# TensorE's order within a place: the row sums ahead of the other units instead of behind them

## The chip, the core and the metric

The kernel runs on one core of a Trainium2 chip. The metric is the device time of one execution in microseconds (us). Engines are named as the profile names them: PE is TensorE (matmuls), PEld its weight loads, DVE is VectorE, ACT is ScalarE, POOL is GpSimd and SP is SyncE. A line such as L828 is a line of the kernel.

## The reference, cut to what matters

One inference step of a one-layer decoder: a mixer block (pooling branch, gated recurrence branch, merge, output projection), then a retrieval block, then a last norm. The change touches the order of work around the retrieval:

```python
def one_block(xb):                                   # xb: rows of tokens, 1024 wide
    q = (xb @ w_q).reshape(PEER_BLOCK, 8, 2, 128)
    s = jnp.einsum('nhpd,hpkd->nhpk', q, keys)
    top_s, top_i = lax.top_k(s, 16)
    ...                                              # the best 16 pairs of keys of each of 8 heads
    idx = jnp.take_along_axis(cand_idx, best_j, axis=-1)
    gsm = jax.nn.softmax(best_s, axis=-1)
    act = jax.nn.gelu(jnp.einsum('nd,nhkd->nhk', xb, expert_u[idx]))
    wts = gsm * act
    return jnp.einsum('nhk,nhkd->nd', wts, expert_v[idx])
```

So each of 576 tokens (64 of the sample batch, 512 of the prompt) gathers 128 rows of `expert_u` and 128 of `expert_v`, 1024 wide, in float32: a dot product with the first, a weighted sum of the second.

## The kernel before

**Tiles and groups.** Tokens go through the mixer in two groups of columns: group 0 (64 sample tokens and 128 of the prompt) and group 1 (384 of the prompt). For the retrieval they are cut into five tiles, 0 and 1 out of group 0, 2 to 4 out of group 1. A tile has 128 partitions. One gather brings a *row*: for each of the 128 partitions one expert's 2048 numbers (u and v side by side), 1 MB in all, into one of eight buffers of `uv_rows`. There are 576 rows, taken in 288 *pairs*.

**A pair's way.** POOL issues the two gathers (`fetch`, L639) as soon as the buffer's row of four pairs before has been used up. DVE makes the dot product (L1428), ACT the weight (L995, L997). A pair then goes on in one of three modes, fixed by `mode(p)` at L46: in mode *lone* ACT multiplies each row by its weight (L1003) and PE adds each of the two rows to `v_sum` by eight transposes (`sum_pair`, L828); in *pair*, *open* and *close* DVE adds rows to one another first (L1439), and PE sums one row of two or of four. A row's buffer is free when PE's sum (semaphore `summed`) or DVE's addition (`added`) is through with it. Pairs 9 to 16 and 47 to 57 are *pair*, 58 to 81 *open* or *close*, and the other 245 are *lone*.

**Places.** From pair 0 on every pair has a *place* in one hand-made list, `SCHEDULE`, which all engines follow, each picking out what is its own. Beside its pair a place has other *units*: products of the mixer for group 1 (`xb`, `u`, `yb`, `mg`, `ba`, `bb`, `out` and the queries `q`, each one bank of PSUM and sixteen matmul records at L740, with 512 KB of weights that SP loads into one of three slots), small products (`rgig` L754, `mix` L767, `tok` L790, the key scores `keytop` L804 and L808), a norm (`norm`, L714), and units that only DVE or ACT has. PE makes a unit in its place; DVE and ACT read what it made in the next place, behind that place's pair. That is what `staggered` lays out, at L225:

```python
s += between(n, 0) + [("read",) + u for u in before] + [("make",) + u for u in units] + between(n, 1)
```

`between` is `around` (L270): what stands at the head of a place and what at its end. Up to place 82 nearly every place has a product of PE, from 83 to 117 most have, and behind that a few `keytop` (124, 136, 153, ... 249) are all.

**Waits on PE.** `sum_pair` waits for ACT's scaled row (or DVE's sum). A product waits for its weights, for its bank of PSUM (six are used in turn) and for its input. PE works in the list's order, so whatever stands behind a waiting instruction waits with it. SP loads weights in the list's order too: a load waits until the product that last used its slot is done, and a load that has to wait holds up those behind it.

Of the kernel before, what the change touches and what calls it, by code (L numbers as in the profile page):

```python
# [45 lines left out]
def mode(p):  # L46

    if FOURS[0] <= p < FOURS[1]:
        return ("open", "close")[(p - FOURS[0]) % 2]
    return "pair" if p in PAIRS else "lone"  # L50
# [55 lines left out]
def norm_units(g, which):  # L106

    return [(kind, g, which) for kind in ("norm", "scale0", "scale1", "shift0", "shift1")]
# [10 lines left out]
def unit_of(name):  # L119

    kind = name.rstrip("0123456789")
    number = name[len(kind):]
    if kind in ("scale", "shift"):
        kind, number = kind + number[0], number[1:]
    return kind, 1, int(number)


def mixer_units(g):

    units = []  # L130
    if g == 0:
        for c in range(8):
            units += [("xb", g, c), ("conv", g, c)]
        units += [("yb", g, 0), ("yb", g, 1)] + [("rgig", g, q) for q in range(4)]
        for r in range(2):
            units += [("rates", g, r)] + [("yb", g, c) for c in ((2, 3, 4), (5, 6, 7))[r]] + [("lru", g, 2 * r), ("lru", g, 2 * r + 1)]
        for q in range(4):
            units += [("u", g, 2 * q), ("u", g, 2 * q + 1), ("pool", g, q)]
        units += [("mg", g, c) for c in range(8)]
        units += [("mix", g, q) for q in range(4)]  # L140
    else:
        units += [("xb", g, c) for c in range(8)] + [("u", g, c) for c in range(6)]
    if g:
        return units
    units += [("mg", g, c) for c in range(8, 16)]
    units += [(k, g, c) for k in ("ba", "bb") for c in range(8)]
    for c in range(8):
        units += [("out", g, c), ("square", g, 1 + c)]
    return units + norm_units(g, 1)


def query_units(g):

    return [("q", g, c) for c in range(16)]


def choice_units(t, y):

    return [(kind, t, y) for kind in ("keytop", "keyrest", "pairtop", "pairrest", "number", "index")]
# [30 lines left out]
def pack(units, places, first):  # L190

    at = {unit: n for n, place in enumerate(places) for unit in place}
    n, left = first, list(RATE)
    for unit in units:
        earliest = max([n] + [at[u] + gap for u, gap in before(unit) if u in at])
        while True:
            fits = all(not c or left[e] - sum(LOADS[u[0]][e] for u in places[n]) >= c - DEBT[e] for e, c in enumerate(LOADS[unit[0]]))
            if n >= earliest and fits and not crowded(places, n, unit):
                break
            left = [RATE[e] + min(SAVED[e], left[e] - sum(LOADS[u[0]][e] for u in places[n])) for e in range(3)]  # L200
            n += 1
        places[n].append(unit)
        at[unit] = n
    return n


def lay(units, places, *at):

    for unit, n in zip(units, at):
        places[n].append(unit)  # L210


def deal(units, places, first, last):

    for n, unit in enumerate(units):
        places[first + n * (last - first) // len(units)].append(unit)


def staggered(places, between):


    s, before = [], []
    for n, units in enumerate(places):
        assert sum(len(products_of(u)) for u in units) <= NBANK
        s += between(n, 0) + [("read",) + u for u in before] + [("make",) + u for u in units] + between(n, 1)  # L225
        before = units
    return s + [("read",) + u for u in before]


def schedule():  # L230

    norm, *scale = norm_units(0, 0)
    start = [[("quad", 0, 0)], [("square", 0, 0)], [norm], [scale[0]], [("quad", 0, 1)], [("modT", 0, 0)], [scale[1]], [scale[2]], [scale[3]]]
    later = {7: [("quad", 0, 2)], 17: [("quad", 0, 3), ("modT", 0, 1)], 27: [("quad", 0, 4), ("modT", 0, 2)]}
    for n, unit in enumerate(mixer_units(0)):
        start.append([unit] + {"scale1": [("quad", 0, 5)]}.get(unit[0], []))
        start += [[u] for u in later.get(n, [])]

    queries = query_units(0)
    key, *rest = choice_units(0, 0)  # L240
    start += [[u] for u in queries[:4] + [("tok", 0, 0), key, queries[4], rest[0], rest[1], queries[5], rest[2], rest[3], queries[6], rest[4], queries[7], ("modT", 0, 3)]]
    s = staggered(start, lambda n, after: [])

    pairs = [(t, j) for t in range(TILES) for j in range(PAIRS_OF[t])]
    places = [[] for _ in pairs]
    lay([("tok", 1, 0)] + queries[8:], places, 0, 0, 1, 1, 2, 2, 3, 3, 4)
    lay([("square", 1, 0)] + norm_units(1, 0), places, 3, 4, 5, 6, 6, 7)
    lay(choice_units(0, 1), places, 0, 0, 1, 2, 2, 3)
    lay(choice_units(0, 2), places, 5, 6, 7, 8, 8, 9)
    lay(choice_units(0, 3), places, 10, 11, 12, 13, 13, 14)  # L250
    for y in range(4):
        lay(choice_units(1, y)[:2], places, 16 + 2 * y, 17 + 2 * y)
    lay(choice_units(1, 0)[2:], places, 25, 26, 27, 28)
    lay(choice_units(1, 1)[2:], places, 31, 33, 34, 37)
    lay(choice_units(1, 2)[2:], places, 47, 49, 51, 53)
    lay(choice_units(1, 3)[2:], places, 55, 57, 59, 61)

    pack(mixer_units(1), places, 8)
    for n, names in BY_PLACE.items():
        places[n] += [unit_of(name) for name in names.split()]  # L260
    queries = query_units(1)
    lay(choice_units(2, 0), places, 87, 88, 89, 90, 91, 92)
    lay([("tok", t, 0) for t in (2, 3, 4)], places, 87, 88, 90)
    for n, unit in enumerate(queries[8:]):
        places[PAIR0[2] + 3 * n].append(unit)
    assert True
    for t, first, last in ((2, PAIR0[2], PAIR0[3] - 22), (3, PAIR0[3] - 24, PAIR0[4] - 20), (4, PAIR0[4] - 20, PAIR0[4] + 40)):
        deal([u for y in range(4) for u in choice_units(t, y) if (t, y) != (2, 0)], places, first, last)

    def around(n, after):  # L270
        t, j = pairs[n]
        if after:
            return [("sum", "pair", t, j)]
        late = 26 if t == 1 else 1
        closing = [("both", "final", t - 1, 0)] * (t > 0 and j == 0) + [("both", "final", t - 1, j - late + 1)] * (t > 0 and late <= j < late + 3)
        return [("pair", "pair", t, j)] + closing

    s += staggered(places, around)
    t = TILES - 1
    s += [("both", "final", t, stage) for stage in (0, 1, 2, 3)]  # L280
    return s
# [1316 lines left out]
```

## Time and profile before

| | |
|---|---|
| median of 3 runs | 1887.1 us (1886.61 to 1889.54) |
| the profiled execution, its own time | 1889.55 us |
| its span, first to last instruction | 1887.7 us |
| mean granted TensorE clock | 0.837 |
| busy: PE, DVE, ACT, POOL | 1460.1, 1244.3, 1093.2, 703.7 us |
| moved by DMA | 730.15 MB, 387 GB/s over the span |

The first 267 us are the mixer of group 0 and the first queries; no row is gathered in them. From there on rows are gathered without a break until the end. PE's clock has two levels, 1.2 and 2.4 GHz; a granted share of 0.5 in a stretch is the lower one. In the views below a record ends as PE's pipeline is modelled, so records that follow one another can overlap a little.

### The profile page before, as it was taken

How to read it: one execution, taken by the hardware profiler on the slowest of the kernel's cores; microseconds unless marked ns; L12 is line 12 of the kernel's file. 1: busy time of each engine (PE TensorE's matmuls, PEld its weight loads, DVE VectorE, ACT ScalarE, POOL GpSimd, SP SyncE). 2: the span in 40 equal slices, each digit the busy share in tenths (PEclk: the TensorE clock that was granted, in tenths of full speed). 3: DMA queues.
4: the chain of work that ended last, by engine and by line, in shares of the span. 5: the costliest groups of instructions: out<-in, count | busy, mean ns of one | idle time of the engine just before them, and what ended most of it. 6: DMA issues, size and time to landing. Idle time of an engine off the chain costs nothing.

```text
span 1887.7 us, 21495 instructions
## 1 busy us (share of the span) xinstructions
PE 1460.1 (77%) x7596; PEld 1159.3 (61%) x7596; DVE 1244.3 (66%) x2846; ACT 1093.2 (58%) x2079; POOL 703.7 (37%) x582
## 2 busy tenths in 40 slices
PE   5899988999999999889776666566666566666676
PEld 4799977667666555566565555455555456555555
DVE  3550247978888788757766676776666677666544
ACT  2511037646895432366666676676767667667665
POOL 0000023333334345434444455444444444345562
PEclk8999988999999999979998676776766776666766
DMA  9876559999999999999999999999999999999995
GB/s 387 341 269 212 200 211 417 417 394 365 418 385 409 418 413 419 418 359 415 420 419 421 420 421 421 421 419 420 417 421 417 421 416 405 420 422 421 420 421 218
DMA packets 121307, 730.15 MB, mean 387 GB/s; under 512 B 13552, under 2 KB 18160, under 8 KB 44784
## 3 DMA queue, kind: packets, MB, share of 16 engines
q0 software_dynamic: 82944, 604.02, 77.6%
q1 hardware_dynamic: 37104, 123.70, 17.2%
q8 instruction: 60, 0.98, 0.2%
q10 hardware_dynamic: 1152, 1.07, 0.2%
q14 instruction: 47, 0.39, 0.1%
HBM read 725.68 MB, written 3.06 MB: 386 GB/s over the span
## 4 chain that ended last, share of the span: by engine, by line
DMA 38%; PE 37%; DVE 12%; ACT 7%; issue 2%; POOL 2%; SPq 0%; DVEq 0%; POOLq 0%; ACTq 0%
DMA t_uv_rows<-in_expert_uv,t_arena 31%; PE bank L740 25%; PE v_sum L828 10%; DMA t_uv_rows<-in_expert_uv,t_idx 5%; DVE t_uv_rows L1428 5%; ACT t_uv_rows L1003 4%; POOL t_uv_rows L639 2%; DMA t_weights<-in_w_in 1%; ACT t_wts L997 1%; DMA t_uv_rows<-in_w_ada 1%; DVE t_uv_rows L1439 1%; PE bank L767 1%; ACT t_gelus L995 1%; PE bank L690 1%; ACT L995 0%
## 5 line engine op out<-in xcount | busy, mean ns | idle before, releaser
L828 PE MATMUL v_sum<-t_ident,t_uv_rows 128*128 128x128 f32 x4168 | 721.0, 338 | 373.4 <-ACT t_uv_rows L1003 353.3
L828 PEld LDWEIGHTS v_sum<-t_ident,t_uv_rows 128*128 128x128 f32 x4168 | 618.7, 176 | 488.5 <-ACT t_uv_rows L1003 441.4
L1428 DVE CUSTOM_DVE_ANT_0 t_uv_rows<-t_uv_rows,t_arena 128x1024 f32<-128x1024 f32 x384 | 468.3, 1226 | 324.1 <-DMA t_uv_rows<-in_expert_uv,t_arena 317.7
L639 POOL DMA_INDIRECT t_uv_rows<-in_expert_uv,t_arena x384 | 463.0, 1206 | 521.1 <-PE v_sum L828 478.6
L1003 ACT ACTIVATE t_uv_rows<-t_uv_rows,t_wts 128x1024 f32<-128x1024 f32 x521 | 598.6, 1149 | 17.0
L740 PE MATMUL bank<-t_arena,t_weights 128*128 128x384 f32 (+1 forms) x1536 | 482.2, 470 | 17.0 <-ACT t_arena L901 8.3
L639 POOL DMA_INDIRECT t_uv_rows<-in_expert_uv,t_idx x192 | 240.1, 1250 | 630.9 <-DVEq L1417 267.6
L740 PEld LDWEIGHTS bank<-t_arena,t_weights 128*128 128x128 f32 x1536 | 287.9, 196 | 176.9 <-issue 20.6
L995 ACT ACTIVATE t_gelus<-t_dots 128x1 f32<-128x1 f32 x576 | 114.0, 198 | 463.6 <-DVE t_dots L1428 462.3
L1428 DVE CUSTOM_DVE_ANT_0 t_uv_rows<-t_uv_rows,t_tok 128x1024 f32<-128x1024 f32 x192 | 230.2, 1223 | 70.6 <-DMA t_uv_rows<-in_expert_uv,t_idx 67.7
L740 PE MATMUL bank<-t_arena,t_uv_rows 128*128 128x192 f32 x1024 | 171.8, 331 | 3.5 <-DVEq L1179 2.6
L740 PEld LDWEIGHTS bank<-t_arena,t_uv_rows 128*128 128x128 f32 x1024 | 170.6, 194 | 4.6 <-issue 4.6
L997 ACT ACTIVATE t_wts<-t_gelus,t_arena 128x1 f32<-128x1 f32 x384 | 113.1, 295 | 12.4
L1439 DVE SCALAR_TENSOR_TENSOR t_uv_rows<-t_uv_rows,t_wts 128x1024 f32<-128x1024 f32 x55 | 70.6, 1283 | 12.9 <-ACT t_wts L997 11.2
L997 ACT ACTIVATE t_wts<-t_gelus,t_gsm 128x1 f32<-128x1 f32 x192 | 56.6, 295 | 6.2
L1308 DVE SCALAR_TENSOR_TENSOR t_arena<-t_arena,bank 128x192 f32<-128x192 f32 (+1 forms) x16 | 7.3, 454 | 65.4 <-PE bank L740 65.2
L1428 DVE DVE_READ_ACCUMULATOR2_ANT t_dots<- 128x1 f32 x576 | 47.3, 82 | 0.0
L931 ACT ACTIVATE t_arena<-bank,t_vecs 128x192 f32<-128x192 f32 (+1 forms) x32 | 16.0, 498 | 52.9 <-PE bank L740 52.8
L888 ACT ACTIVATE t_arena<-t_tok 128x192 f32<-128x192 f32 x16 | 5.1, 358 | 65.0 <-DVE t_tok L1319 61.4
L690 PE MATMUL bank<-t_uv_rows,t_silu_c 128*32 128x256 f32 x384 | 25.2, 418 | 17.5 <-DMA t_uv_rows<-in_w_ada 17.5
L995 ACT ACT_TABLE_LOAD x27 | 34.6, 1283 | 0.5
L690 PEld LDWEIGHTS bank<-t_uv_rows,t_silu_c 128*32 128x32 f32 x384 | 13.3, 119 | 27.3 <-issue 21.4
(195 smaller groups left out, 853.4 us busy)
## 6 DMA issues: line engine op xcount, KB each, us to landing
t_uv_rows<-in_w_ada SPq DMA_DIRECT2D x20, 1024.0 KB, 7.2
t_uv_rows<-in_w_in SPq DMA_DIRECT2D x20, 1024.0 KB, 9.8
t_weights<-in_w_in SPq DMA_DIRECT2D x40, 512.0 KB, 8.6
t_weights<-in_w_q SPq DMA_DIRECT2D x32, 512.0 KB, 7.8
t_uv_rows<-in_expert_uv,t_arena POOLq DMA_INDIRECT x384, 14.6
t_tok<-in_keys_t SPq DMA_DIRECT2D x20, 256.0 KB
t_uv_rows<-in_w_ada SPq DMA_DIRECT2D x8, 512.0 KB, 16.3
t_uv_rows<-in_w_branch_a SPq DMA_DIRECT2D x4, 1024.0 KB, 4.8
```

The costliest lines, as they stand in the source:

```text
L639: pool.indirect_dma_start(out=row(r), out_offset=None, in_=A["expert_uv"], in_offset=bass.IndirectOffsetOnAxis(ap=idx_of(t)[:, n:n + 1], a ...
L690: ins = nc.tensor.matmul(bank[32 * q:32 * q + 32, 0:WB], silu_c[:, k, :], four[q][:, k, :], start=k == 0, stop=k == KT - 1, tile_position= ...
L740: ins = nc.tensor.matmul(bank[:, 0:n], w[:, k, :], src[:, k, :], start=k == 0, stop=k == KT - 1)
L767: ins = nc.tensor.matmul(bank[:, 0:n], w[:, k, j * P:(j + 1) * P], pooled[:, 2 * q + k, :], start=k == 0, stop=k == 1)
L828: ins = nc.tensor.matmul(v_sum[:, k * P:(k + 1) * P], v[:, k * P:(k + 1) * P], ident[:, :], is_transpose=True, start=r == of_tile[0] and k ...
L931: nc.scalar.activation(dst, bank[:, 0:n], ACT.Tanh, scale=0.5, bias=vec(("b_gate_a", "b_gate_b")[c // 8])[:, c % 8:c % 8 + 1]).then_inc(ta ...
L995: nc.scalar.activation(gelus[:, col(r)], dots[:, col(r)], ACT.Gelu_apprx_tanh).then_inc(gelu_done, 1)
L997: nc.scalar.activation(wts[:, col(r)], gelus[:, col(r)], ACT.Copy, scale=gsm_of(t)[:, n:n + 1]).then_inc(weight_done, 1)
L1003: nc.scalar.activation(v, v, ACT.Copy, scale=wts[:, col(r)]).then_inc(scaled_done, 1)
L1308: V.scalar_tensor_tensor(out=ga[:, c, :], in0=ga[:, c, :], scalar=1.0, in1=bank[:, 0:n], op0=ALU.add, op1=ALU.mult).then_inc(taken[kind], 1)
L1428: V.tensor_tensor_reduce(out=u, in0=u, in1=h2_rows(t), scale=1.0, scalar=0.0, op0=ALU.mult, op1=ALU.add, accum_out=dots[:, col(r)]).then_i ...
L1439: V.scalar_tensor_tensor(out=v, in0=v, scalar=wts[:, col(r + 1)], in1=row(r)[:, D:], op0=ALU.mult, op1=ALU.add).then_inc(added, 1)
```

## The change

In a place whose pair is *lone*, `sum` is moved from the end of the place to its head, behind `pair` and what closes the tile before. In the other two modes it stays at the end.

```diff
     def around(n, after):
         t, j = pairs[n]
+        total = [("sum", "pair", t, j)]
         if after:
-            return [("sum", "pair", t, j)]
+            return [] if mode(n) == "lone" else total
         late = 26 if t == 1 else 1
         closing = [("both", "final", t - 1, 0)] * (t > 0 and j == 0) + [("both", "final", t - 1, j - late + 1)] * (t > 0 and late <= j < late + 3)
-        return [("pair", "pair", t, j)] + closing
+        return [("pair", "pair", t, j)] + closing + (total if mode(n) == "lone" else [])
```

Of a *lone* place's `sum` only PE has work: DVE's part of `sum` (L1481 to L1486) is empty in that mode, ACT and POOL pass it by. So DVE, ACT, POOL and SP have the same instructions in the same order as before, and PE the same instructions in another order: in the 64 *lone* places that have a product of PE (0 to 5, 8, 17 to 43, 45, 83 to 91, 93, 94 and eighteen up to 249) the products now stand behind the two rows' sums.

## Rows read from the trace of the kernel before

**Rows 1.** The page's 40 equal slices of the span: what DMA moved in each.

```profile
GB/s 387 341 269 212 200 211 417 417 394 365 418 385 409 418 413 419 418 359 415 420 419 421 420 421 421 421 419 420 417 421 417 421 416 405 420 422 421 420 421 218
```

**Rows 2.** The page's DMA queues (packets, MB, share), then issues (KB each, us to landing).

```profile
q0 software_dynamic: 82944, 604.02, 77.6%
...
t_weights<-in_w_in SPq DMA_DIRECT2D x40, 512.0 KB, 8.6
```

**Rows 3.** Stretches: length, busy PE, PEld, DVE, ACT, POOL, clock, DMA share, GB/s.

```profile
270.00:340.00 70.00, 54.36 (x310) 46.62 (x309) 46.71 (x114) 47.84 (x92) 24.55 (x22) 0.85 1.02 418
...
400.00:460.00 60.00, 60.00 (x288) 41.89 (x287) 45.83 (x145) 30.09 (x60) 17.72 (x17) 0.99 0.95 359
460.00:520.00 60.00, 57.19 (x275) 39.52 (x274) 53.85 (x112) 50.93 (x87) 22.34 (x20) 1.00 1.01 416
520.00:580.00 60.00, 60.00 (x283) 41.42 (x282) 48.69 (x78) 51.71 (x90) 21.46 (x19) 1.00 0.98 386
580.00:820.00 240.00, 217.64 (x817) 136.60 (x816) 201.31 (x317) 94.98 (x223) 108.07 (x76) 0.96 1.02 418
820.00:860.00 40.00, 40.00 (x217) 29.47 (x216) 19.97 (x62) 25.52 (x50) 13.52 (x13) 0.98 0.90 343
```

**Rows 4.** Timeline of PE, places 82 to 83: start, length, instruction, idle before.

```profile
806.70 3.67 PE L828 MATMUL v_sum<-t_ident,t_uv_rows 128*128 128x128 f32 x16 [0.92 <-ACT t_uv_rows L1003]
815.66 8.32 PE L740 MATMUL bank<-t_arena,t_weights 128*128 128x384 f32 x16 [5.29 <-ACT t_arena L901]
823.82 1.91 PE L828 MATMUL v_sum<-t_ident,t_uv_rows 128*128 128x128 f32 x16
```

**Rows 5.** Timelines of ACT and then of POOL in the same stretch.

```profile
813.77 1.15 ACT L1003 ACTIVATE t_uv_rows<-t_uv_rows,t_wts 128x1024 f32<-128x1024 f32 x1
...
811.42 0.95 POOL L639 DMA_INDIRECT t_uv_rows<-in_expert_uv,t_idx  x1 [0.30 <-issue]
825.13 0.97 POOL L639 DMA_INDIRECT t_uv_rows<-in_expert_uv,t_idx  x1 [12.75 <-PE v_sum L828]
```

**Rows 6.** Timeline of PE, places 17 to 19.

```profile
385.36 5.33 PE L740 MATMUL bank<-t_arena,t_weights 128*128 128x384 f32 x16
...
397.16 7.12 PE L740 MATMUL bank<-t_arena,t_weights 128*128 128x384 f32 x16 [2.63 <-DMA t_weights<-in_w_in]
404.12 1.91 PE L828 MATMUL v_sum<-t_ident,t_uv_rows 128*128 128x128 f32 x16
405.86 5.33 PE L740 MATMUL bank<-t_arena,t_weights 128*128 128x384 f32 x16
411.03 1.91 PE L828 MATMUL v_sum<-t_ident,t_uv_rows 128*128 128x128 f32 x16
```

**Rows 7.** Timelines of ACT and then of POOL in the same stretch.

```profile
391.65 1.15 ACT L1003 ACTIVATE t_uv_rows<-t_uv_rows,t_wts 128x1024 f32<-128x1024 f32 x1
...
393.07 1.56 POOL L639 DMA_INDIRECT t_uv_rows<-in_expert_uv,t_idx  x1 [0.30 <-issue]
405.43 1.57 POOL L639 DMA_INDIRECT t_uv_rows<-in_expert_uv,t_idx  x1 [10.79 <-PE v_sum L828]
```

**Rows 8.** Timeline of PE, place 0, and the last query of place 4.

```profile
268.00 1.04 PE L790 MATMUL bank<-t_ident,t_arena 128*128 128x128 f32 x8
268.87 2.77 PE L740 MATMUL bank<-t_arena,t_weights 128*128 128x192 f32 x16
271.57 0.67 PE L808 MATMUL bank<-t_tok,t_arena 128*64 128x128 f32 x8
277.20 1.97 PE L828 MATMUL v_sum<-t_ident,t_uv_rows 128*128 128x128 f32 x8 [4.97 <-ACT t_uv_rows L1003]
...
306.74 2.77 PE L740 MATMUL bank<-t_arena,t_weights 128*128 128x192 f32 x16
```

**Rows 9.** Timeline of PE, place 34, where the sum waits for ACT.

```profile
503.55 2.81 PE L754 MATMUL bank<-t_arena,t_tok 128*128 128x384 f32 x8
508.66 1.09 PE L828 MATMUL v_sum<-t_ident,t_uv_rows 128*128 128x128 f32 x8 [2.30 <-ACT t_uv_rows L1003]
```

## The prediction

> **What bounds the kernel now.** I read the page's slices first, then stretches of the trace, then the timelines of PE, ACT and POOL where the stretches show a dip. From 267 us on DMA is the bound: slices 7 to 39 hold 417 to 422 GB/s but for a few [rows 1], and the long stretches between move 416 to 418 [rows 3]. A row is 604.02 MB / 576 = 1.05 MB [rows 2], which takes 2.5 us at 418 GB/s, a pair 5.0; a product's 512 KB of weights take 1.25. So an engine's time counts only where it leaves DMA without a transfer to do. Three stretches show that [rows 3]. From 400 to 460 us DMA moves 359 GB/s, which leaves 60 x (1 - 359/418) = 8.5 us unused; from 520 to 580, 386, that is 4.6; from 820 to 860, 343, that is 7.2. That is 20.3 us in all, and no order of PE's work can give more. In all three PE is busy for the whole stretch (60.00, 60.00, 40.00).
>
> Why DMA stands still there: a buffer comes free at PE's sum, and the sum stands behind a product. At 815.66 PE begins a product that waited 5.29 us for its input, and the sum of place 83 follows at 823.82 [rows 4]; ACT had that pair's second row scaled at 813.77 + 1.15 = 814.9, and POOL issues nothing from 811.42 to 825.13, 12.75 us of which it waits for that sum [rows 5]. At 397.16 a product begins that waited 2.63 us for weights, and the sum behind it runs at 404.12 [rows 6]; the rows were scaled at 392.8, and POOL waited 10.79 us [rows 7].
>
> **The change part by part.** No instruction is added or removed, and only PE's order differs. DVE, ACT, POOL and SP keep theirs, but wait for PE at other times. Where PE is the bound, a place costs 411.03 - 404.12 = 6.91 us: 411.03 - 405.86 = 5.17 for the product and 405.86 - 404.12 = 1.74 for the sums [rows 6]. Moving the sums ahead gives two things: every sum is done one product (5.2 us) earlier, and every product one pair of sums (1.7 us) later. PE's total does not change. Four stretches differ.
>
> *Places 82 to 94 (806 to 885 us): gain.* Place 83's sum no longer waits for the product: it can start at 814.9 less one row, about 813.4, and at the lower clock, where a place's two rows took 3.67 us [rows 4], it ends at about 817.2 instead of 825.6. It uses PE's wait, so the product that began at 815.66 loses 1.5 us at most. Its rows' successors are issued at 815.6 and 817.5 instead of 825.1 and later, before DMA's last transfer in hand ends. From there each of places 84 to 88 frees its buffers up to 6.9 us earlier, a product and a pair of sums, and less where small units stand between. PE needs 6.91 us a place against DMA's 5.0 + 1.25 = 6.25, so DMA runs dry again by 0.66 us a place over the two or three places before the products end. Of 7.2 us unused I take back 6.0. The bounds are 7.2 (all) and 3.0 (ACT's scale, which follows the read of the product before, holds the later sums).
>
> *Places 0 to 8 (267 to 345 us): loss.* Before place 0's rows have come PE makes 1.04 + 2.77 + 0.67 us of units, end to end 268.00 to 272.24, and then idles 4.97 us for ACT [rows 8]. Now these 4.2 us stand behind the wait and the sum. In the next places PE is nearly full, so they are not won back. The last query of place 4 begins 4.2 us later for that, 1.9 for the place's sums that now go first, and about 1.2 for weights whose loads start later, since a load waits for its slot's product: 7.3 in all, 314 instead of 306.74. The norm behind it gates DVE's next dot products and the input of the first product of group 1, so PE's products go on 7.3 us late. Bounds: 6.1 (no wait for weights) and 11.5 (all the moved units at the lower clock, 4.2 more). What this costs DMA is less: DMA is full there (418 [rows 3]) and a 512 KB load, 1.25 us of transfer, lands after 8.6 [rows 2], so some 7 us of transfers stand queued. The sums up to place 4 come no later than before; those of 5 to 8 come 3 to 7 us later. I take 3.0 us of unused DMA, between 0 and 7.3, nearer to the queue that covers it.
>
> *Places 17 to 46 (385 to 583 us): gain, most of it on paper.* PE is the bound here, so a sum that comes one product earlier fills DMA's holes early, and DMA then waits for PE later: by the last *lone* place, which has no product, sum and products stand where they did. What remains: at place 18 the sums (1.74) fit into the 2.63 us wait for weights [rows 6], and with less idle time the product behind it should not take 7.12 but nearer 5.33, so PE is 3.0 us less late, 7.3 - 3.0 = 4.3. The sums of places 19 to 45 come 5.2 + 1.7 - 6.0 = about 0.9 us earlier than before, since the products are some 6 us late. So the rows of places 47 to 50 are issued at times from 0.9 earlier to 4.3 later, with an emptier queue. I have the last of these land about 1 us earlier than before, so DMA's loss of 3.0 at the start turns into a lead of 1.0: a gain of 4.0. The bounds are 9 (the first hole filled, nothing given back) and 0. One stall could be added: at place 34 PE waits 2.30 us for ACT [rows 9], and there the sums now have one product less to wait behind; I price it at nothing, since PE comes to that place late from the start and so finds ACT done, and at 5.2, a whole product, if that is wrong.
>
> *Places 47 to 81 (583 to 806 us).* These modes keep their order. PE comes in 4.3 us late, but is busy only 217.64 of 240 us [rows 3], and 22 us of waits take that up; for the places until they do I add 1.0 us of DMA (0 to 3).
>
> *Places 95 to 287.* DMA is full [rows 1] and PE idle between sums; the products there move into PE's free time. Nothing.
>
> Sum: 3.0 - 4.0 + 1.0 - 6.0 = -6.0 us. The profiled execution took 1889.55 us, 2.45 above the median 1887.1, so the forecast is 1883.5 for it and 1881 for the median.
>
> **A rule that speaks against the change.** PE's product after the 5.29 us wait took 8.32 us and the one after 2.63 us took 7.12, against 5.33 for one without a wait [rows 4, 6]; after 2.30 us idle at place 34 the clock stayed up (1.00 in that stretch [rows 3]). The Trainium skill, page "TensorE: Matmul & The Clock Gate", section "Loop structure matters more than you think", says that a loop which waits for data ahead of each burst of matmuls lets PE go cold, so that the burst runs at the lower clock. By that rule the change, which puts the wait for rows ahead of the products, would lose what the trace prices at 1.8 to 3.0 us a product.
>
> **The rivals.**
> *The late start carries through (slower).* For it: PE is busy all of 400 to 460 and 520 to 580, so nothing there wins time back. If the queue at 320 to 350 us runs dry, PE's 7.3 us become DMA's in full, the stall at place 34 adds 5.2, and the last part gives only 3.0: 1889.55 + 7.3 + 5.2 - 3.0 = 1899.0, or 1896.6 for the median; with the 6.0 of my last part 1893.6. It decides if place 8's first product of group 1 ends later than about 350 us and DMA shows a dip before 360. Against it: DMA was full there with a queue.
> *The holes only move (same).* PE's 6.91 a place is more than DMA's 6.25, so each filled hole reopens behind; only 3.0 of the last part stays, the rest is nought: 1886.5, 1884.1 for the median. For it: the totals of PE are unchanged.
> *The start costs nothing (faster still).* The queue covers it, the first two holes give 5 and the third 7.2: 1877.4, 1874.9 for the median.
> *The cold products.* If four products of 17 to 46 begin cold, 4 x 3.0 = 12 us more on PE, of which the waits from 583 to 806 take up what they can, say half: 1889.6, 1887.1 for the median.
>
> **How the numbers follow.** Forecast 0.47, late start 0.15, holes move 0.18, start for nothing 0.15, cold products 0.05. A measurement of this kernel tells 0.2% (3.8 us) from no change: faster is below 1883.3, slower above 1890.9. The forecast's own range, 1877 to 1885, lies to 0.40 below that bound and 0.07 above it. Faster: 0.40 + 0.15 = 0.55. Same: 0.07 + 0.18 + 0.05 = 0.30. Slower: 0.15. The range 1873 to 1891 takes in all but the late start and some of the far ends.
>
> **What would show it.** In the changed kernel's trace POOL's gap of 12.75 us before 825 should be gone, with the sum that frees it near 813 to 817 and 820 to 860 above 400 GB/s. The stretch 400 to 460 should be nearer 418 and some later one before 583 lower. The last query of place 4 should begin near 314 and the first stretch to 360 lose up to 3 us of transfer. I am wrong if DMA has a new dip before 400 of more than 5 us, or if 820 to 860 keeps its dip.

## The result: 0.5% slower, not faster

The changed kernel took 1897.39 us (median of 12 runs, 1891.6 to 1899.81), beside 1889.33 us for the kernel before in the same comparison. The ratio is 1.0047 (95% interval 1.0038 to 1.0056), so about 9 us slower. The forecast was 1881 with a range to 1891: both the sign and the range were missed. Lines of the changed kernel are one higher than before (sums L829, products L741, dot products L1429, scaling L1004, gathers L640), and those of the experiments one higher again. The profiled execution has a span of 1897.1 us, 9.4 more than before, and a clock of 0.834.

Stretches of the changed kernel (length, busy PE, PEld, DVE, ACT, POOL, granted clock, DMA share, GB/s), to be laid beside [rows 3]:

```profile
270.00:340.00 70.00, 51.74 (x305) 46.13 (x306) 42.76 (x100) 43.68 (x83) 25.03 (x22) 0.82 1.01 414
340.00:400.00 60.00, 59.73 (x253) 39.36 (x253) 51.58 (x137) 33.95 (x71) 20.28 (x20) 0.98 0.96 377
400.00:460.00 60.00, 58.53 (x286) 40.99 (x285) 47.16 (x157) 28.83 (x57) 16.26 (x16) 1.00 1.01 412
460.00:520.00 60.00, 56.99 (x274) 40.33 (x273) 57.67 (x122) 54.58 (x95) 24.33 (x20) 0.97 0.98 389
520.00:580.00 60.00, 59.44 (x272) 40.03 (x271) 48.04 (x80) 46.09 (x79) 22.33 (x17) 1.00 0.98 383
580.00:820.00 240.00, 221.88 (x844) 140.61 (x843) 198.41 (x313) 96.07 (x227) 110.33 (x78) 0.97 1.01 413
820.00:860.00 40.00, 36.95 (x187) 27.45 (x186) 19.79 (x57) 26.50 (x52) 12.78 (x12) 0.93 1.00 401
860.00:900.00 40.00, 35.88 (x177) 26.46 (x176) 26.47 (x60) 26.72 (x51) 14.89 (x13) 0.94 1.00 398
900.00:940.00 40.00, 30.46 (x156) 23.74 (x157) 29.08 (x84) 24.05 (x45) 14.57 (x12) 0.83 0.89 330
940.00:1060.00 120.00, 91.72 (x494) 70.30 (x492) 79.46 (x191) 82.64 (x151) 57.39 (x49) 0.88 1.01 419
```

The same view of the kernel before, for the three stretches that [rows 3] leave out:

```profile
340.00:400.00 60.00, 56.43 (x245) 37.09 (x244) 54.10 (x147) 33.12 (x68) 22.44 (x20) 0.99 1.02 417
...
860.00:900.00 40.00, 36.74 (x192) 26.68 (x191) 28.35 (x68) 27.27 (x51) 16.98 (x14) 0.96 1.02 419
900.00:940.00 40.00, 29.01 (x167) 21.53 (x166) 28.17 (x78) 28.02 (x50) 18.89 (x17) 0.96 1.02 419
```

DMA time left unused is the length times (1 - rate / 419). Before against after:

| stretch | before | after | difference | the prediction's term |
|---|---|---|---|---|
| 270 to 400 | 0.5 | 6.8 | +6.3 | places 0 to 8, +3.0 |
| 400 to 460 | 8.6 | 1.0 | -7.6 | places 17 to 46, -4.0, |
| 460 to 820 | 5.7 | 12.9 | +7.2 | and 47 to 81, +1.0 |
| 820 to 860 | 7.3 | 1.7 | -5.6 | places 82 to 94, -6.0 |
| 860 to 940 | 0.0 | 10.5 | +10.5 | places 95 to 287, nothing |

The sum is +10.8, near the span's +9.4 (1 GB/s of rounding is 0.6 us in 240). From 940 us on both move 419 or 420 GB/s. The gain at 820 came as forecast, the one at 400 came and was given back, the start lost twice what was forecast, and a hole opened at 860 to 940 us, where the prediction had nothing. PE is not full in that hole: 30.46 of 40 us. What makes it stand is a wait.

**The hole at 900 us.** Timelines of the changed kernel, first PE, then DVE (start, length, instruction, idle before):

```profile
882.19 3.57 PE L829 MATMUL v_sum<-t_ident,t_uv_rows 128*128 128x128 f32 x16 [3.40 <-ACT t_uv_rows L1004]
885.59 5.33 PE L741 MATMUL bank<-t_arena,t_weights 128*128 128x384 f32 x16
...
892.50 5.33 PE L741 MATMUL bank<-t_arena,t_weights 128*128 128x384 f32 x16
897.66 1.91 PE L829 MATMUL v_sum<-t_ident,t_uv_rows 128*128 128x128 f32 x16
901.89 3.06 PE L829 MATMUL v_sum<-t_ident,t_uv_rows 128*128 128x128 f32 x16 [2.31 <-DVEq L1463]
904.74 5.95 PE L741 MATMUL bank<-t_arena,t_weights 128*128 128x384 f32 x16
910.53 1.05 PE L805 MATMUL bank<-t_tok,t_arena 128*128 128x128 f32 x8
```

```profile
899.61 2.16 DVE L1456 SCALAR_TENSOR_TENSOR t_tok<-v_sum,t_mod_t,t_tok 128x128 f32<-128x128 f32 x8 [7.57 <-PE v_sum L829]
...
911.62 0.89 DVE L1344 MAX8 t_choice<-bank 128x8 f32<-128x128 f32 x4 [7.18 <-PE bank L805]
...
915.08 1.23 DVE L1429 CUSTOM_DVE_ANT_0 t_uv_rows<-t_uv_rows,t_arena 128x1024 f32<-128x1024 f32 x1 [0.19 <-DVE t_choice L1346]
```

And of the kernel before, PE and then DVE in the same places:

```profile
871.95 5.33 PE L740 MATMUL bank<-t_arena,t_weights 128*128 128x384 f32 x16
...
878.86 5.33 PE L740 MATMUL bank<-t_arena,t_weights 128*128 128x384 f32 x16
...
889.16 1.38 PE L828 MATMUL v_sum<-t_ident,t_uv_rows 128*128 128x128 f32 x8 [2.01 <-ACT t_uv_rows L1003]
890.34 6.76 PE L740 MATMUL bank<-t_arena,t_weights 128*128 128x384 f32 x16
896.94 1.05 PE L804 MATMUL bank<-t_tok,t_arena 128*128 128x128 f32 x8
```

```profile
893.54 2.15 DVE L1455 SCALAR_TENSOR_TENSOR t_tok<-v_sum,t_mod_t,t_tok 128x128 f32<-128x128 f32 x8
```

Place 95 is tile 1's last pair, place 96 tile 2's first. At place 96 DVE reads the finished `v_sum` (L1456), and at place 97 the scores of the `keytop` of place 96 (L1344). Read the two kernels as a chain. Before, PE makes the products of places 93 and 94 at 871.95 and 878.86, each ahead of its place's sum, and place 95's sum is done at 890.5. The product of place 96 then runs from 890.34, ahead of its sum, while DVE reads `v_sum` at 893.54 without a wait, and `keytop` is done at 898.0. After, the products of 93 and 94 stand behind their places' sums. Place 93's sum waits 3.40 us for a scaled row (882.19), so these products begin at 885.59 and 892.50, 13.6 us later than before (9.8 of them brought along from place 91), and place 95's sum, which comes behind place 94's product in both kernels, at 897.66. DVE waits 7.57 us for that sum, and PE then waits 2.31 us for DVE's read, since place 96's sum overwrites `v_sum`. Only behind that sum come place 96's product and `keytop`, and DVE waits 7.18 us more. The dot products of pair 98, whose second row landed at 902.2 us, stand behind that wait and begin at 915.08. The rows lie in their buffers, POOL has none to fill, and DMA runs dry. Each engine's order is fixed, so one late unit of PE holds up rows that have nothing to do with it.

**The start.** PE of the changed kernel, to be laid beside [rows 8] (first line) and the place where the modes change, with POOL's line behind it:

```profile
276.21 1.97 PE L829 MATMUL v_sum<-t_ident,t_uv_rows 128*128 128x128 f32 x8 [8.95 <-ACT t_uv_rows L1004]
...
312.00 2.87 PE L741 MATMUL bank<-t_arena,t_weights 128*128 128x192 f32 x16 [0.65 <-DMA t_weights<-in_w_q]
...
339.78 1.97 PE L829 MATMUL v_sum<-t_ident,t_uv_rows 128*128 128x128 f32 x8 [0.51 <-ACT t_uv_rows L1004]
341.55 11.11 PE L741 MATMUL bank<-t_arena,t_weights 128*128 128x384 f32 x32
352.49 1.04 PE L829 MATMUL v_sum<-t_ident,t_uv_rows 128*128 128x128 f32 x8
```

```profile
353.80 1.04 POOL L640 DMA_INDIRECT t_uv_rows<-in_expert_uv,t_idx  x1 [6.29 <-PE v_sum L829]
```

The same place of the kernel before:

```profile
331.75 3.59 PE L740 MATMUL bank<-t_arena,t_weights 128*128 128x384 f32 x8
336.12 2.85 PE L740 MATMUL bank<-t_arena,t_weights 128*128 128x384 f32 x8 [0.78 <-ACT t_arena L901]
338.80 1.91 PE L828 MATMUL v_sum<-t_ident,t_uv_rows 128*128 128x128 f32 x16
340.55 5.33 PE L740 MATMUL bank<-t_arena,t_weights 128*128 128x384 f32 x16
345.71 1.04 PE L828 MATMUL v_sum<-t_ident,t_uv_rows 128*128 128x128 f32 x8
```

PE's first wait is 8.95 us, not 4.97, since the units that filled it stand behind it. Place 4's last query begins at 312.00, not 306.74. And there is a *seam*: place 8 (*lone*) has its product behind its sum, place 9 (*pair*) still ahead of it, so two products stand in one piece of 11.11 us (x32) between the sums of 8 and 9. Place 9's sum comes at 352.49 where it was 345.71, and POOL waits 6.29 us for it.

The late query also reaches the rows through DVE. The norm's product (L715) stands behind it on PE, and on DVE the read of the norm stands ahead of the dot products of pair 6. DVE's line after, then before:

```profile
320.06 0.56 DVE L1155 TENSOR_SCALAR t_arena<-bank 128x384 f32<-128x384 f32 x1 [11.82 <-PE bank L715]
```

```profile
314.70 0.56 DVE L1154 TENSOR_SCALAR t_arena<-bank 128x384 f32<-128x384 f32 x1 [3.10 <-PE bank L714]
```

DVE stands for 11.82 us and not 3.10, and pair 6's dot products begin 6.3 us later, counted from POOL's first gather.

**The gain at place 83.** PE and then POOL of the changed kernel, beside [rows 4, 5]:

```profile
818.49 3.67 PE L829 MATMUL v_sum<-t_ident,t_uv_rows 128*128 128x128 f32 x16 [2.99 <-ACT t_uv_rows L1004]
821.96 6.37 PE L741 MATMUL bank<-t_arena,t_weights 128*128 128x384 f32 x16
```

```profile
820.74 1.00 POOL L640 DMA_INDIRECT t_uv_rows<-in_expert_uv,t_idx  x1 [3.24 <-PE v_sum L829]
```

The sum fills part of PE's wait, the product behind it takes 6.37 us and not 8.32, and POOL's gap of 12.75 us is one of 3.24.

### The profile page after: what moved, and what is told of

Read it like the earlier page. It is cut to its first block, busy times and chain, and to the rows that moved or that the text cites. A ratio compares the mean times of both kernels' runs of the same rounds, so it can differ in the third digit from the quotient of the medians.

```text
span 1897.1 us, 21495 instructions
## 1 busy us (share of the span) xinstructions
PE 1465.4 (77%) x7596; PEld 1164.0 (61%) x7596; DVE 1242.7 (66%) x2846; ACT 1091.3 (58%) x2079; POOL 708.0 (37%) x582
## 4 chain that ended last, share of the span: by engine, by line
PE 35%; DMA 34%; DVE 16%; ACT 10%; issue 3%; POOL 2%; SPq 0%; DVEq 0%; POOLq 0%; ACTq 0%
DMA t_uv_rows<-in_expert_uv,t_arena 29%; PE bank L741 23%; PE v_sum L829 9%; DVE t_uv_rows L1429 6%; ACT t_uv_rows L1004 5%; DMA t_uv_rows<-in_expert_uv,t_idx 2%; POOL t_uv_rows L640 2%; ACT t_wts L998 1%; DVE t_uv_rows L1440 1%; DMA t_uv_rows<-in_w_ada 1%; DMA t_weights<-in_w_q 1%; PE bank L768 1%; DVE t_arena L1214 1%; ACT t_gelus L996 1%; ACT L996 1%
## 5 line engine op out<-in xcount | busy, mean ns | idle before, releaser
L829 PE MATMUL v_sum<-t_ident,t_uv_rows 128*128 128x128 f32 x4168 | 734.4, 342 | 387.4 <-ACT t_uv_rows L1004 366.1
L829 PEld LDWEIGHTS v_sum<-t_ident,t_uv_rows 128*128 128x128 f32 x4168 | 629.4, 178 | 506.0 <-ACT t_uv_rows L1004 457.9
L1429 DVE CUSTOM_DVE_ANT_0 t_uv_rows<-t_uv_rows,t_arena 128x1024 f32<-128x1024 f32 x384 | 467.8, 1226 | 318.9 <-DMA t_uv_rows<-in_expert_uv,t_arena 312.9
L640 POOL DMA_INDIRECT t_uv_rows<-in_expert_uv,t_arena x384 | 465.4, 1212 | 525.8 <-PE v_sum L829 481.8
L1004 ACT ACTIVATE t_uv_rows<-t_uv_rows,t_wts 128x1024 f32<-128x1024 f32 x521 | 598.5, 1149 | 17.0
L741 PE MATMUL bank<-t_arena,t_weights 128*128 128x384 f32 (+1 forms) x1536 | 478.3, 468 | 8.3 <-issue 2.9
L640 POOL DMA_INDIRECT t_uv_rows<-in_expert_uv,t_idx x192 | 241.9, 1260 | 631.2 <-DVEq L1418 274.1
L741 PEld LDWEIGHTS bank<-t_arena,t_weights 128*128 128x128 f32 x1536 | 286.9, 195 | 166.1 <-issue 11.6
L1429 DVE CUSTOM_DVE_ANT_0 t_uv_rows<-t_uv_rows,t_tok 128x1024 f32<-128x1024 f32 x192 | 228.7, 1221 | 46.0 <-DMA t_uv_rows<-in_expert_uv,t_idx 43.1
L741 PE MATMUL bank<-t_arena,t_uv_rows 128*128 128x192 f32 x1024 | 171.3, 331 | 3.5 <-DVEq L1180 2.7
L741 PEld LDWEIGHTS bank<-t_arena,t_uv_rows 128*128 128x128 f32 x1024 | 170.0, 193 | 4.6 <-issue 4.6
L1440 DVE SCALAR_TENSOR_TENSOR t_uv_rows<-t_uv_rows,t_wts 128x1024 f32<-128x1024 f32 x55 | 70.5, 1282 | 20.2 <-ACT t_wts L998 19.1
L934 ACT ACTIVATE t_arena<-bank 128x192 f32<-128x192 f32 (+1 forms) x32 | 12.9, 408 | 63.4 <-PE bank L741 63.4
L1429 DVE DVE_READ_ACCUMULATOR2_ANT t_dots<- 128x1 f32 x576 | 47.2, 82 | 0.0
```

Source lines behind the costliest of these rows:

```text
L640: pool.indirect_dma_start(out=row(r), out_offset=None, in_=A["expert_uv"], in_offset=bass.IndirectOffsetOnAxis(ap=idx_of(t)[:, n:n + 1], a ...
L741: ins = nc.tensor.matmul(bank[:, 0:n], w[:, k, :], src[:, k, :], start=k == 0, stop=k == KT - 1)
L829: ins = nc.tensor.matmul(v_sum[:, k * P:(k + 1) * P], v[:, k * P:(k + 1) * P], ident[:, :], is_transpose=True, start=r == of_tile[0] and k ...
L1004: nc.scalar.activation(v, v, ACT.Copy, scale=wts[:, col(r)]).then_inc(scaled_done, 1)
L1429: V.tensor_tensor_reduce(out=u, in0=u, in1=h2_rows(t), scale=1.0, scalar=0.0, op0=ALU.mult, op1=ALU.add, accum_out=dots[:, col(r)]).then_i ...
L1440: V.scalar_tensor_tensor(out=v, in0=v, scalar=wts[:, col(r + 1)], in1=row(r)[:, D:], op0=ALU.mult, op1=ALU.add).then_inc(added, 1)
```

## The experiments

Each kernel is the changed one with a list of the *lone* places in which the sum goes ahead; in the others it stays behind. The edit is the same in all, and only the list differs:

```diff
+AHEAD = range(0, 9)
-            return [] if mode(n) == "lone" else total
+            return [] if n in AHEAD else total
-        return [("pair", "pair", t, j)] + closing + (total if mode(n) == "lone" else [])
+        return [("pair", "pair", t, j)] + closing + (total if n in AHEAD else [])
```

Ratios are to the kernel before, run beside them, with 95% intervals; 0.001 is 1.9 us. Below only the list is given.

### Where the time goes: the four parts by themselves

```diff
+AHEAD = range(0, 9)
```

> Sums ahead only in places 0 to 8, all other places as before. Theory A (the loss has two seats, the start and the places from 89 on, and the sums of places 83 to 88 are a gain): 5 to 7 us slower than before, since in the changed kernel's trace DMA had moved 5.7 us less by 400 us. Theory B (the loss is spread over the mixer's places 17 to 46, where every product is one pair of sums later): within 1 us of before. Theory C (products that stand behind a wait start at the lower clock, from 900 us on above all): 1 to 2 us slower.

1.0039 (1.0027 to 1.0051), +7.4 us: a little over theory A.

```diff
+AHEAD = range(17, 47)
```

> Sums ahead only in places 17 to 46. Theory A: within 3 us of before, a lead of DMA by 460 us that is given back by 630. Theory B: 6 to 10 us slower. Theory C: 1 to 3 us slower.

0.9985 (0.9975 to 0.9995), -2.8 us: theory A. Stretches 400 to 460 and 520 to 580 move 405 and 380 GB/s, where they moved 359 and 386 [rows 3].

```diff
+AHEAD = range(83, 89)
```

> Sums ahead only in places 83 to 88. Theory A: 4.5 to 6.5 us faster than before, the dip of DMA between 820 and 860 gone and no new one. Theory B: the same gain. Theory C: 0 to 3 us faster, as the first product there starts after a wait in both kernels.

0.9978 (0.9969 to 0.9987), -4.2 us, a little short of theory A; 820 to 860 move 410 GB/s, and nothing is lost behind.

```diff
+AHEAD = range(89, 288)
```

> Sums ahead only in places 89 to 249. Theory A: 8 to 11 us slower than before, with DMA's new dip between 900 and 940 us, made by DVE's two waits for PE (for the last sum of the tile before and for the key scores). Theory B: within 1 us of before. Theory C: 3 to 5 us slower, and the products themselves, not the waits, are longer.

1.0013 (1.0004 to 1.0022), +2.5 us: none of the three theories, and far less than theory A expected, though the two waits of DVE are there (4.0 and 7.2 us). The four parts add up to +7.4 - 2.8 - 4.2 + 2.5 = +2.9 us, and the whole costs about 9. So some 6 us arise only together; the five intervals leave that figure uncertain by about 4 us.

### The hole at 900: which places, and why it costs more in the whole

```diff
+AHEAD = [p for p in range(288) if p not in (*range(9, 17), *range(47, 82)) and not 89 <= p <= 104]
```

> The sums go ahead of the units in every single-row place but 89 to 104, where they stay behind. Theory A (the loss of 850 to 940 us is made where the sum ahead pushes the products of places 94 and 96 behind it): no dip there, so the time is that of the start, the mixer and places 83 to 88 together, +7.4 - 2.8 - 4.2 = +0.4 us of the kernel before, ratio 1.000 (0.998 to 1.002), and 900 to 940 us at 410 GB/s or more. Theory B (the loss is made by all places after 88 alike, or by the late start of everything): the time stays within 3 us of the change as made, ratio 1.003 to 1.006, and a dip somewhere after 850.

0.9996 (0.9987 to 1.0005), and 420 GB/s from 900 to 940. Theory A holds: without places 89 to 104 the parts do add up (+0.4 expected). These sixteen places cost (1.0047 - 0.9996) x 1887 = 9.6 us of the whole.

```diff
+AHEAD = [p for p in range(288) if p not in (*range(9, 17), *range(47, 82)) and p not in (94, 96)]
```

> As the change, but for two places, 94 and 96, whose sum stays behind the place's other units. Theory A1 (two waits of DVE make the dip: for the last query of place 94, which the final of tile 1 reads, and for the key unit of place 96, which place 97 reads, each standing behind a sum): the dip of 900 to 940 is mostly gone, DMA is at most 5 us behind the kernel before at 950 us, not 10, ratio 1.001 to 1.003. Rival B1 (ACT's wait of 3 to 4 us for every product of 89 to 104, some fourteen of them, makes it): two places of fourteen change little, ratio 1.004 to 1.005, and the dip stays.

1.0030 (1.0018 to 1.0041), at the end of theory A1's range: a third of the 9 us gone. (Theory A1 words the first wait loosely: DVE waits for place 95's sum, which stands behind place 94's query.) DVE's wait for `keytop` fell from 7.2 to 1.2 us, the other rose to 8.3, and the dip moved ahead instead of going. A stretch and then PE of this kernel:

```profile
860.00:900.00 40.00, 36.31 (x177) 26.26 (x176) 26.18 (x63) 26.32 (x49) 15.50 (x13) 0.96 0.92 356
```

```profile
883.54 10.49 PE L742 MATMUL bank<-t_arena,t_weights 128*128 128x384 f32 x32
```

The experiment made a seam of its own: place 93's product behind its sum and place 94's ahead of its own stand in one piece of 10.49 us. So it doesn't tell the two waits apart. The next but one undoes both together, without such a seam.

```diff
+AHEAD = range(83, 105)
```

> Sums ahead in places 83 to 104 alone: the places that gain by themselves (83 to 88, -4.2 us) and the next sixteen, which with all places behind them cost +2.5 us by themselves. Theory A (over places 88 to 108 the chain of PE, ACT and DVE, not DMA, sets the pace once the sums are ahead: from DVE's second dot product of place 88 to that of place 108 it took 110.4 us with places 89 to 249 changed and 112.0 in the change as made, against 106.1 before and 101.7 with 83 to 88 alone, so rows that landed earlier for the sake of places 83 to 88 only lie in their buffers and that gain is lost): 110 us or more there again, and +2 to +4 us of the kernel before, ratio 1.001 to 1.002. Rival B (the parts add up, and what the whole loses beyond their sum comes from the late start): -4.2 + 2.5 = -1.7 us, ratio 0.9991, and 106 us or less in that stretch.

1.0019 (1.0004 to 1.0035), +3.6 us: theory A, and not the -1.7 of the sum of parts. (The figures in this expectation and in the next run from the second dot product of place 89, not 88, to that of place 108.) That stretch took 111.8 us; before it was 106.2, with 83 to 88 alone 101.8, with 89 to 249 alone 110.4 and in the change 112.0. DVE's waits (us in total, times, longest), then the last stretch:

```profile
DVE t_tok L1457 <- PE v_sum L830: 8.5, 1, 8.5
DVE t_choice L1345 <- PE bank L806: 7.2, 1, 7.2
```

```profile
900.00:940.00 40.00, 31.84 (x162) 23.80 (x162) 26.15 (x75) 25.04 (x45) 15.63 (x14) 0.86 0.91 340
```

So most of the interaction (3.6 + 1.7 = 5.3 of the 6 us) sits here and has little to do with the start. DMA's lead from place 83 to 88 is a stock of rows in buffers; to turn it into time the engines must run faster than DMA behind it (101.8 us). With the sums ahead the chain through PE, ACT and DVE sets the pace at 110 to 112 us, and the lead is lost, on top of what the chain costs by itself.

```diff
+AHEAD = [p for p in range(288) if p not in (*range(9, 17), *range(47, 82)) and not 93 <= p <= 96]
```

> As the change, but places 93 to 96 keep the sum behind. Theory A (the seat is where tile 2 begins: DVE stops there for the sum of place 95 and the key unit of place 96, with rows landed behind it): both of DVE's waits are below 2 us, the time from the second dot product of place 88 to that of place 108 falls from 112 to 103 us or less, ratio 1.000 to 1.001. Rival (every one of places 89 to 104 adds its share, by ACT's wait for the product): 4 of 11 products undone, ratio 1.003 to 1.0045, and still a dip below 380 GB/s somewhere from 860 to 940 us.

1.0004 (0.9995 to 1.0012): theory A. Four places undone win back 1.0047 - 1.0004 = 0.0043, 8 of the 9.6 us of places 89 to 104. Place 93's product begins at 879.16, with no wait, and not at 885.59, and `keytop` at 899.89 and not 910.53. The stretch from 89 to 108 takes 101.9 us, and DVE's two waits are all but gone:

```profile
DVE t_tok L1457 <- PE v_sum L830: 1.6, 1, 1.6
DVE t_choice L1345 <- PE bank L806: 0.9, 1, 0.9
```

### The gains: independent, and how much of the second hole can be kept

```diff
+AHEAD = (*range(17, 47), *range(83, 89))
```

> Sums ahead in places 17 to 46 and 83 to 88 alone, the two stretches that gained when moved by themselves (-2.8 and -4.2 us). If the two gains are independent: -7.0 us, ratio 0.9963 (0.995 to 0.9975), a version faster than both kernels. If they draw on the same reserve (rows landed early in one make the other's hole smaller): -4 us or less, ratio 0.998 or more.

0.9967 (0.9954 to 0.9979), 1881.29 us: the gains add up, and this kernel is faster than both.

```diff
+AHEAD = (*range(17, 28), *range(83, 89))
```

> Sums ahead in places 17 to 27 and 83 to 88 alone. Where the lead that 17 to 46 win by 460 us is given back at 510 to 630 us because PE is the bound there in either order (rival 2 of the prediction, holes only move): the same as with 17 to 46 and 83 to 88, -6 to -7 us, ratio 0.9963 to 0.997. If it is the order of places 28 to 46 that loses it: up to 4 us more is kept, ratio 0.9945 to 0.9955.

0.9968 (0.9956 to 0.9980), 1880.96 us: the same. Stretches 400 to 460, 460 to 520 and 520 to 580 of this kernel:

```profile
400.00:460.00 60.00, 60.00 (x293) 42.14 (x292) 48.84 (x154) 33.04 (x66) 17.97 (x18) 1.00 1.00 406
460.00:520.00 60.00, 56.46 (x261) 37.94 (x260) 54.09 (x106) 51.31 (x87) 17.68 (x16) 1.00 0.99 390
520.00:580.00 60.00, 60.00 (x302) 42.65 (x300) 47.25 (x78) 48.67 (x84) 28.17 (x20) 1.00 0.98 377
```

The hole at 400 is filled (359 before), and those behind it grow (416 and 386 before), with PE busy for 60.00 us of the last stretch here and for 58.46 with places 28 to 46 ahead as well. That is the rival *the holes only move*, for this part. With places 28 to 46 ahead, POOL shows another way to give the lead back. In the changed kernel:

```profile
476.19 0.94 POOL L640 DMA_INDIRECT t_uv_rows<-in_expert_uv,t_idx  x1 [9.08 <-DVEq L1418]
```

A gather needs not only a free buffer but also the row numbers that DVE chooses. The buffers are free here, and the gather waits 9.08 us for the numbers (1.62 us at 471.65 before; 9.1 in both other kernels with 17 to 46 ahead, nothing in this one). From 460 to 470 us DMA moves 307 GB/s there and not 406 as before.

### The start, place by place

```diff
+AHEAD = (0,)
```

> The sum goes ahead in place 0 alone, the one place where 4.2 us of other units move behind PE's first wait for a row. Theory A (these 4.2 us, done later in a stretch where PE has nothing to spare, are most of the start's loss): +4 to +5 us of the kernel before, ratio 1.0021 to 1.0027. Rival (the loss comes at place 4, whose last query stands behind the sums and opens the norm, and at the places between): +2 us or less, ratio below 1.001.

1.0014 (1.0005 to 1.0023), +2.6 us: between the two.

```diff
+AHEAD = range(1, 9)
```

> Sums ahead in places 1 to 8 alone, place 0 as before. Places 0 to 8 together cost +7.4 us and place 0 alone +2.6. If the two parts add: +4.8 us, ratio 1.0025 (1.0015 to 1.0035). If the cost comes only from both together (4.2 us of units behind the first wait, and each later place full of PE work so that they are never won back): +1 us or less, ratio below 1.0007.

1.0042 (1.0028 to 1.0056), +7.9 us: neither. Places 1 to 8 alone cost what 0 to 8 cost, so place 0, on which the prediction hung 4.2 of its 7.3 us, isn't needed for the loss. PE's wait for scaled rows from 265 to 345 us was 13.3 us before, 15.7 with place 0 alone, 19.1 with 1 to 8 and 19.3 with 0 to 8: what is moved out of one wait lies under the next, and PE loses some 6 us once. Counted from POOL's first gather, the last query of place 4 begins 4.1 us later than before with place 0 alone, 6.4 with 1 to 8 and 6.2 with 0 to 8, and DVE waits 8.8, 12.1 and 11.7 us for the norm behind it. That names the way to the rows, but no run moves the norm alone, so its share isn't shown.

```diff
+AHEAD = range(0, 8)
```

> Sums ahead in places 0 to 7, place 8 as before. With 0 to 8 (and with 1 to 8) PE makes the product of place 8 and that of place 9, which goes ahead of its sum in the mode that begins there, in one piece of 11.11 us between the sums of 8 and 9; POOL waits 6.29 us for the sum of place 9 and 340 to 370 us move 338 to 349 GB/s, not 418, which is the whole loss of 5 to 6 us. Theory A (this seam is the loss): with place 8 as before the seam is gone, the sum of place 9 comes some 4 us earlier than in the change, 340 to 370 us at 400 GB/s or more, +2 us of the kernel before or less, ratio 1.000 to 1.001. Rival (PE's products are 5 to 6 us late from the waits before, in whatever order they then stand): 340 to 370 us at 365 GB/s or less, +5 us or more, ratio 1.0025 or more.

1.0023 (1.0013 to 1.0033), +4.3 us. Theory A expected 400 GB/s at 340 to 370 and fails; the rival expected 5 us or more and is the nearer one. The last query begins 5.8 us later than before, and DVE waits 11.1 us for the norm.

```diff
+AHEAD = (8,)
```

> Sum ahead in place 8 alone. Theory A (a seam makes one piece of two products, but PE here is not late, so the piece begins some 5 us earlier, at about 336 us, and ends at about 347): the sum of place 9 1 to 2 us later than before, +0 to +2 us, ratio 1.000 to 1.001. Rival (the seam by itself, whatever PE did before, costs the whole 5 to 6 us): ratio 1.0025 or more.

1.0011 (1.0001 to 1.0020), +2.1 us, at the upper end of theory A. The query is not late (0.2 us earlier), and DVE's wait for the norm is 2.9 us.

The stretch 340 to 370 us with places 0 to 8, with 0 to 7 and with 8 alone (418 GB/s before):

```profile
340.00:370.00 30.00, 30.00 (x117) 18.54 (x116) 26.07 (x63) 15.05 (x34) 8.31 (x8) 0.98 0.90 342
```

```profile
340.00:370.00 30.00, 30.00 (x132) 19.62 (x131) 28.59 (x72) 17.53 (x40) 12.78 (x11) 1.00 0.92 361
```

```profile
340.00:370.00 30.00, 30.00 (x121) 18.87 (x120) 27.15 (x65) 15.37 (x35) 9.29 (x9) 1.00 1.01 415
```

Counted from POOL's first gather, place 9's sum comes 7.8 us later than before with 0 to 8, 4.8 with 0 to 7 and 1.6 with 8 alone, and DMA leaves 5.5, 4.2 and 0.3 us unused in that stretch: by this estimate its queue covers 2.3, 0.6 and 1.3 of those us. So there are two causes: the late query with its waits, about 4.3 us, and the seam on top of them. The times put the seam at 3.1 us (7.4 - 4.3), with intervals that leave it uncertain by some 3 us; DMA's unused time in the stretch puts it at 1.3 (5.5 - 4.2).

```diff
+AHEAD = [p for p in range(288) if p not in (*range(9, 17), *range(47, 82)) and p not in (8, 93, 94, 95, 96)]
```

> As the change, but places 8 and 93 to 96 keep the sum behind. The kernel with 93 to 96 undone took 1.0004 of the kernel before; if the seam at place 8 is worth its 5 to 6 us beside that: ratio 0.9970 to 0.9980, faster than before by about as much as 17 to 46 and 83 to 88 alone. If undoing place 8 does nothing: 1.000 to 1.001.

0.9988 (0.9978 to 0.9998): 0.0016, or 3.0 us, below the kernel in which only 93 to 96 are undone. That is less than expected and agrees with the seam's 3.1, within intervals as wide. With five places undone the change is a small gain, still behind the 0.9967 of the two stretches alone.

## Why the prediction was wrong, point by point

- *The bound, and three holes* (right). Wherever time was lost or won, DMA stood idle or no longer did, and the rates of the stretches account for it.
- *Places 82 to 94, -6.0* (right in mechanism and, for the hole, in size). 5.6 us of the hole are back. Alone, places 83 to 88 gave -4.2 (3.0 to 7.2 forecast). Places 89 to 94 stand in this term too, but nothing was worked out for them; they belong to the next point. POOL issued at 820.74, 5.1 us behind the forecast 815.6, by as much as everything is late there (the sum of place 82 begins at 811.82, not 806.70 [rows 4]).
- *Places 95 to 287, "DMA is full [rows 1] and PE idle between sums; the products there move into PE's free time. Nothing."* (Wrong: the step that turned the sign. Against its four terms the table is off by 3.3, 2.6, 0.4 and 10.5 us, and the 10.5 are here.) The products do move into PE's free time, but DVE and ACT read them behind the next pair and stand still until then, with rows queued behind. The prediction said that DVE and ACT "wait for PE at other times" and then gave those waits no price here. DVE's two waits are 7.57 and 7.18 us, and DMA leaves 10.5 us unused from 860 to 940. The row that would have shown it was in the trace of before: DVE reads `v_sum` at 893.54 without a wait, with place 96's product under way on PE since 890.34. That product, and `keytop` behind it, ran while DVE read, and the change put both behind the next sum, which has to wait for that read. About 9.6 us hang on places 89 to 104, some 8 of them on 93 to 96. Places 105 to 249 cost nothing that can be measured: they are ahead in the kernel that took 0.9996.
- *Places 0 to 8, +3.0* (direction right, size short). The last query of place 4 began 6.2 us later, counted from the first gather, where 7.3 was forecast with bounds of 6.1 and 11.5. What failed is the size of the cover: I took DMA's queue to hide more than half of that, 4.3 us, and by the estimate above it hid 0.6 to 2.3. The prediction's own sign of being wrong, a new dip of more than 5 us before 400, came true with 6.3. Two details were wrong as well: place 0 isn't the seat (alone it makes the query 4.1 us late, as reckoned, but 1 to 8 without it make it 6.4 late), and the seam at places 8 and 9 was not seen, although the prediction asked what the last *lone* place does at 46.
- *Places 17 to 46 and 47 to 81, -4.0 and +1.0* (the hole at 400 right, the sum not). By themselves 17 to 46 gave -2.8, near the -3.0 of the two terms, but the terms were reckoned for the whole, where PE comes in late, and there the stretches 400 to 820 give 7.6 - 7.2 = 0.4. The agreement of the -2.8 is luck. At place 34 PE was not late, as I argued when I priced its stall at nothing, but early: the place's sum began at 495.52 and not 508.66 [rows 9], 12.3 us earlier counted from POOL's first gather, with 0.39 us of wait, and it is now place 35's sum, at 503.24, that waits 2.62 us for ACT. What the early sums won at 400 they lost from 460 on, to DVE's choice of rows among other things (1.62 us of wait before, 9.08 in the change).
- *The rivals.* "The late start carries through" named the right sign and 1896.6 as its worst, near the 1897.4 measured. Its first half held: the query's 6.2 us became 6.3 of DMA, with a dip before 360 us, one of its two signs. The rest came by another way: it added 5.2 us at place 34, but the loss came 400 us later, and the last part gave its gain. "The holes only move" holds for 17 to 46. "The start costs nothing" and "the cold products" fell (the granted clock was 0.97 to 1.00 from 400 to 580 us).
- *The rule on cold bursts.* The product behind the moved sum took 6.37 us at place 83 and 5.95 at 96, against 8.32 [rows 4] and 6.76 before. The granted clock at place 83 was 0.50 under the sum and 0.83 under the product; before, it was 0.64 under the product and 1.00 under the sum behind it. So the sum in front takes the slow clock's part, and the two together take 10.04 us against 10.23. By that the rule of the Trainium skill, page "TensorE: Matmul & The Clock Gate", section "Loop structure matters more than you think", didn't decide this case: that loop has one kind of burst behind its wait, this place has two.

What stays open: which of places 1 to 7 make the query late, whether a norm made earlier would give the start's 4.3 us back, what makes the rest of the loss from 460 to 820, and whether DVE's two waits at 96 and 97 could each be lifted alone by reading `keytop` or `v_sum` a place later. None of these was tried.

## What to carry to other kernels

When engines follow one fixed order, an operation's place is worth what waits behind it on *every* engine: for each moved product look up its reader, what is queued behind the reader, and whether the product was filling somebody else's wait. Look hardest at the ends of what is changed, where the old order meets the new one and two long units come to stand together, and where tiles change. Parts that gain a lead for a transfer engine keep it only if the engines behind can run faster than the transfer, so test the part together with its successor, not alone.

## What was not expected of the hardware

The first 265 us are the same instructions in all these kernels, and yet POOL's first gather was issued between 264.25 and 267.72 us. A difference of 2 or 3 us between two profiles is thus not the edit's until it is counted from a common event behind that.
